# Late weight slabs asked for in steps: when a kernel's SyncE queue issues its streams of weights

## The chip, the cores and the metric

The kernel runs on one Trainium2 chip as one program on all 8 of its cores (cores 0 to 3 are one die, 4 to 7 the other). Each core has its own share of the rows and its own sample, and no core waits for another. The metric is the device time of the slowest core, in microseconds (us). Each core has five engines with a queue of instructions each: TensorE (PE; its weight loads appear as PEld), VectorE (DVE), ScalarE (ACT), GpSimd (POOL) and SyncE (SP). SP does no arithmetic here: it waits for semaphores and issues transfers, in the order in which they are written.

## The reference

One step of a decoder layer for a prompt of 512 rows and for 8 samples of one row each (each core takes 64 rows of the prompt and one sample), width 1024. A projection of the layer's input feeds two token mixers. One is a sliding-window softmax attention of 8 heads with three dilations. The other is a linear recurrence of 8 heads with a matrix state of 64 x 64:

```python
def step(S, inp):
    r_t, w_t, k_t, v_t, kk_t, a_t = inp
    sa = jnp.einsum('bhvk,bhk->bhv', S, -kk_t)
    S = S * w_t[:, :, None, :] + sa[..., None] * (kk_t * a_t)[:, :, None, :] + v_t[..., None] * k_t[:, :, None, :]
    return S, jnp.einsum('bhvk,bhk->bhv', S, r_t)
...
h, k_new, v_new, wkv_T = token_mixer(x, ...)          # ends with mixed @ w_out
x1 = layer_norm(ALPHA * x + h, ln1_g, ln1_b)
f, conv_T = conv_ffn(x1, ...)                         # w_ffn_in, conv of width 3, silu gate, w_ffn_out
y = layer_norm(ALPHA * x1 + f, ln2_g, ln2_b)
```

The output projection `w_out` (1024 x 1024) and the two matrices of the gated feed-forward (1024 x 5632 and 2816 x 1024) are the "late" weights; everything in this text turns on when they are fetched.

## The kernel before, in words

The program is written engine by engine, with the order of every queue by hand and one semaphore for each kind of event. Its stages are, in order of time: the projections of the input (to about 160 us of the profiled span); the recurrence in chunks of 128 rows, with attention worked off beside it (to about 277 us); the output projection with `w_out`; the first norm; the feed-forward; the second norm.

The recurrence needs the inverse of a triangular matrix for each of 4 blocks of 128 rows and 8 heads. Blocks are taken in two waves of two blocks (`w` = 0, 1), and each wave doubles the inverse over 6 levels, so that there are `STEPS` = 12 steps, numbered `i` = 0 to 11. In a step TensorE makes for both blocks (`k` = 0, 1) a "halving" (its end is counted in `q_ps`, two for each step), then a "doubling", then transposes of the inverse. VectorE masks and subtracts in between (`p_ready`, `xt_ready`) and ScalarE copies out (`x_ready`, 14 for each wave, of which the last two are the copies of the diagonals, L1002). The halving of the next to last step, `i` = 10, has 32 products for each block, that of the last step 16. Beside the steps `i` = 9 and 10 TensorE makes the rows' own scores from `kx` and `bx` (`sc_ps`). After the last step come the ends of the chain over the chunks, `y_ready`, and then the output projection.

The late weights come as 19 slabs of 128 x 4096 numbers of 4 bytes, 2 MB each: slabs 0 and 1 are `w_out`, 2 to 12 the first matrix of the feed-forward, 13 to 18 the second. Each is split by ScalarE into a high half (L1074, `s_hi`; slab 0 in four quarters at L1047) and by VectorE into a low half (`slab_lows`), and TensorE multiplies high by high, low by high and high by low. Slab 0 has a place of its own; slab `l` from 1 on lies in place `(l - 1) % 5`, of which three are in `raw` (they overlay the rooms of attention), one is `raw_late` and one `raw_last`. Slabs from 5 on are asked for when `slab_used` says that a place is free.

SP's queue around the change (L661 to L698): once attention's products are done (`a_pv`) it asks for slabs 0, 1, 2 and 3 in a row. It then waits for the end of the inverse (`xt_ready` at 24) and asks for slab 4; then it waits for the recurrence's output (`state_ready`, `y_ready`) and asks for `xo` (the rows of x for the norm's residual), the norm's gain and bias `lnp` (one row each, laid out 80 times), and `cstate` (the convolution's state); then come the outputs of the state and slab 5. VectorE waits for `xo` and `cstate` together (`xo_landed` at 32) ahead of the first norm, whose first instruction is L1634, and for `lnp` inside it:

```python
ve.wait_ge(xo_landed, 32)
norm(0, xo)
```

`room2` is one stretch of memory that holds `kx`, `vx`, `kkx`, `bx`, `attk` and `vatt` during the recurrence, in this order, and the norm's tiles later. `kkx` is read up to step 10 (`chain_rhs`); `kx` and `bx` are read last by the rows' own scores.

Of the kernel before, what the change touches and what calls it, by code (L numbers as in the profile page):

```python
# [16 lines left out]
D = 1024  # L17
# [15 lines left out]
NR = 80  # L33
# [6 lines left out]
NB = T // P  # L40
NLEV = 7
STEPS = NB // 2 * (NLEV - 1)
# [49 lines left out]
RAW = 3  # L92
# [51 lines left out]
def layer(nc, a):  # L144
    perm = ExitStack()

    def sem(name):
        return perm.enter_context(nc.semaphore(name))

    def sb(stack, name, shape, dt=F32):  # L150
        return stack.enter_context(nc.sbuf_tensor(name, shape, dt))
# [126 lines left out]
            first_low = first_slab  # L278
    r2c = ExitStack()
    xo = sb(r2c, "xo", [NR, D])  # L280
    z = sb(r2c, "z", [NC, D])
    x1 = sb(r2c, "x1", [NC, D])
    lnp = sb(r2c, "lnp", [NR, 2, D])
    x1_hi = sb(r2c, "x1_hi", [P, KT, NC], F32R)
    x1_lo = sb(r2c, "x1_lo", [P, KT, NC], F32R)
    cstate = sb(r2c, "cstate", [P, FT, 2])
# [54 lines left out]
    def slab_raw(l):  # L341

        return slab_place(l, first_slab, raw, raw_late, raw_last)
# [16 lines left out]
    def slab_size(l):  # L360
        return SLAB if l < N_LATE - 1 else SLAB * (FT - DOWN_K * (N_DOWN - 1)) // DOWN_K
# [87 lines left out]
    xo_landed = sem("xo_landed")  # L449
    ln1_landed = sem("ln1_landed")  # L450
# [62 lines left out]
    x_ready = sem("x_ready")  # L513
# [39 lines left out]
    q_ps = sem("q_ps")  # L553
# [7 lines left out]
    sc_ps = sem("sc_ps")  # L561
# [40 lines left out]
    def _(sp):  # L602
# [63 lines left out]
        def slab(l):  # L666
            n = slab_size(l)
            if l == RING:

                sp.wait_ge(slab_used, 1)  # L670
            if l > RING:

                sp.wait_ge(slab_used, l - RING + 1)
            sp.dma_start(slab_raw(l)[:, 0:n], a["late"][l, :, 0:n]).then_inc(slab_landed[(l - 1) % RING if l else RING], 16)

        for l in range(RAW + 1):
            slab(l)

        sp.wait_ge(xt_ready, 2 * STEPS)
        slab(RAW + 1)  # L680

        sp.wait_ge(state_ready, NB)
        sp.wait_ge(y_ready, 1)
        sp.dma_start(xo[:, :], a["xo"]).then_inc(xo_landed, 16)
        for k, n in enumerate(("ln1_g", "ln1_b")):
            sp.dma_start(lnp[:, k, :], a[n].broadcast_to([NR, D])).then_inc(ln1_landed, 16)
        sp.dma_start(cstate[:, :, :], a["cstate"]).then_inc(xo_landed, 16)
        for p in range(2):
            sp.dma_start(a["wkv_out"][rows(p)], s0[rows(p), :, rows(p)]).then_inc(outs, 16)
# [1784 lines left out]
```

## Time and profile before

| | |
|---|---|
| time, median of 3 runs | 401.08 us (399.36 to 402.98) |
| the profiled execution | 402.7 us, its longest span 400.9 us (core 2) |
| spans of the 8 cores | 393.5 to 400.9 us |
| PE, PEld, DVE, ACT, POOL busy on core 2 | 95%, 75%, 70%, 53%, 5% of the span |
| DMA on core 2 | 61.82 MB, 154 GB/s over the span |
| chain that ended last | PE 82%, DVE 8%, ACT 5%, DMA 3% |

The profile is of one execution and of its slowest core, core 2, unless another is named. The granted clock is the share of TensorE's full clock of 2.4 GHz that it was given: 1.00 is that, 0.50 is 1.2 GHz. "issue" in the chain and behind an instruction is time in which the engine waited for nothing that the profile shows. The DMA rows tell packets of ordinary transfers (queue q1) apart from packets that carry instructions (q8 and q14). Times in a row are us from the start of that core's span, and the cores' zero points are their own.

### The profile page before, as it was taken

How to read it: one execution, taken by the hardware profiler on the slowest of the kernel's cores; microseconds unless marked ns; L12 is line 12 of the kernel's file. 1: busy time of each engine (PE TensorE's matmuls, PEld its weight loads, DVE VectorE, ACT ScalarE, POOL GpSimd, SP SyncE). 2: the span in 40 equal slices, each digit the busy share in tenths (PEclk: the TensorE clock that was granted, in tenths of full speed). 3: DMA queues.
4: the chain of work that ended last, by engine and by line, in shares of the span. 5: the costliest groups of instructions: out<-in, count | busy, mean ns of one | idle time of the engine just before them, and what ended most of it. 6: DMA issues, size and time to landing. Idle time of an engine off the chain costs nothing.

```text
span 400.9 us, 9168 instructions; the slowest of 8 cores (393.5 to 400.9 us)
## 1 busy us (share of the span) xinstructions
PE 380.5 (95%) x3917; PEld 302.0 (75%) x3917; DVE 282.0 (70%) x436; ACT 213.1 (53%) x305; POOL 20.8 (5%) x23
## 2 busy tenths in 40 slices
PE   7999999999999998899999999899988999999992
PEld 3899999999999886778688788798544555556550
DVE  1768963799775384687654767457889699989934
ACT  3576544464355354433425223527556999998801
POOL 0000000000000430100000010000200000000400
PEclk9999999999999999999999999859999999999997
DMA  7953143353020240101000019991967999999500
GB/s 219 321 239 106 56 157 109 125 200 100 23 90 2 73 121 15 30 15 30 15 2 2 16 25 350 335 320 61 285 213 251 323 333 348 339 330 337 220 2 27
DMA packets 11141, 61.82 MB, mean 154 GB/s; under 512 B 2774, under 2 KB 3186, under 8 KB 8156
## 3 DMA queue, kind: packets, MB, share of 16 engines
q1 hardware_dynamic: 11100, 61.23, 45.8%
q8 instruction: 31, 0.51, 0.5%
q14 instruction: 10, 0.08, 0.1%
HBM read 60.37 MB, written 0.85 MB: 153 GB/s over the span
## 4 chain that ended last, share of the span: by engine, by line
PE 82%; DVE 8%; ACT 5%; DMA 3%; issue 1%; SPq 1%; ACTq 0%; DVEq 0%
PE banks L1716 77%; DVE slab_lows L1179 3%; DMA w_raw<-in_w 3%; PE banks L1968 1%; ACT xx L994 1%; PE banks L2038 1%; PE banks L1929 1%; PE banks L2342 1%; ACT hu L1091 1%; DVE jtmp L1617 0%; DVE sscore L1376 0%; PE banks L1832 0%; SPq L612 0%; DVE off L1463 0%; DVE x L1182 0%
## 5 line engine op out<-in xcount | busy, mean ns | idle before, releaser
L1716 PE MATMUL banks<-x_hi,w_hi 128*128 128x258 f32 x272 | 76.5, 288 | 1.0 <-ACT x_hi L847 0.7
L1716 PE MATMUL banks<-x_lo,w_hi 128*128 128x258 f32 x272 | 76.5, 283 | 0.6 <-DVE x_lo L1179 0.6
L1716 PE MATMUL banks<-x_hi,w_lo 128*128 128x258 f32 x272 | 76.7, 284 | 0.0
L1716 PEld LDWEIGHTS banks<-x_hi,w_hi 128*128 128x128 f32 x272 | 50.6, 189 | 3.7 <-issue 2.3
L1716 PEld LDWEIGHTS banks<-x_lo,w_hi 128*128 128x128 f32 x272 | 51.4, 189 | 0.8 <-issue 0.7
L1716 PEld LDWEIGHTS banks<-x_hi,w_lo 128*128 128x128 f32 x272 | 51.3, 189 | 0.0
L1179 DVE TENSOR_TENSOR slab_lows<-raw,s_hi 128x3584 fp32r<-128x3584 f32 (+1 forms) x11 | 44.8, 4084 | 4.7 <-ACT s_hi L1074 4.3
L1074 ACT ACTIVATE s_hi<-raw 128x3584 fp32r<-128x3584 f32 (+1 forms) x11 | 36.8, 3357 | 2.1 <-DMA raw<-in_late 1.1
L1716 PE MATMUL banks<-s_hi,x_hi 128*67 128x512 f32 x77 | 32.9, 440 | 1.1 <-DVE slab_lows L1179 1.1
L756 ACT ACTIVATE w_hi<-w_raw 128x1024 fp32r<-128x1024 f32 x17 | 18.0, 1061 | 27.8 <-DMA w_raw<-in_w 27.7
L1716 PE MATMUL banks<-s_hi,x_lo 128*67 128x512 f32 x77 | 29.6, 397 | 0.0
L1179 DVE TENSOR_TENSOR w_lo<-w_raw,w_hi 128x1024 fp32r<-128x1024 f32 x17 | 20.7, 1225 | 9.7 <-ACT w_hi L756 9.3
L994 ACT ACTIVATE xx<-banks 128x256 f32<-128x256 f32 (+1 forms) x24 | 9.7, 403 | 19.4 <-PE banks L1968 18.7
L1716 PE MATMUL banks<-slab_lows,x_hi 128*67 128x512 f32 x49 | 18.3, 394 | 0.8 <-DVE slab_lows L1179 0.8
L1716 PEld LDWEIGHTS banks<-s_hi,x_hi 128*67 128x67 f32 x77 | 10.5, 137 | 10.7 <-issue 2.6
L776 ACT ACTIVATE pre<-banks 128x516 f32<-128x516 f32 x13 | 7.8, 603 | 18.8 <-PE banks L1716 18.7
L1716 PEld LDWEIGHTS banks<-s_hi,x_lo 128*67 128x67 f32 x77 | 10.6, 137 | 9.3 <-issue 3.2
L1716 PE MATMUL banks<-s_hi,h_hi 128*67 128x512 f32 x40 | 15.8, 396 | 0.0
L1716 PE MATMUL banks<-s_hi,h_lo 128*67 128x512 f32 x40 | 15.7, 393 | 0.0
L1716 PE MATMUL banks<-xx,at 64*64 64x64 f32 x640 | 12.1, 221 | 3.2 <-ACT xx L994 2.6
L1716 PEld LDWEIGHTS banks<-xx,at 64*64 64x64 f32 x640 | 10.5, 134 | 5.8 <-ACT xx L994 5.5
L1716 PEld LDWEIGHTS banks<-xt,pc_even 64*64 64x64 f32 x384 | 11.7, 135 | 3.6 <-issue 2.4
(356 smaller groups left out, 802.7 us busy)
## 6 DMA issues: line engine op xcount, KB each, us to landing
raw<-in_late SPq DMA_DIRECT2D x11, 2048.0 KB, 13.7
w_raw<-in_w SPq DMA_DIRECT2D x17, 512.0 KB, 3.3
raw_late<-in_late SPq DMA_DIRECT2D x3, 2048.0 KB, 12.3
raw_last<-in_late SPq DMA_DIRECT2D x3, 2048.0 KB, 13.0
own_raw<-in_w_qr SPq DMA_DIRECT2D x3, 1024.0 KB, 5.6
first_float<-in_late SPq DMA_DIRECT2D x1, 2048.0 KB, 8.7
abias<-in_abias SPq DMA_DIRECT2D x8, 132.0 KB
x_raw<-in_x SPq DMA_DIRECT2D x2, 512.0 KB, 8.6
```

The costliest lines, as they stand in the source:

```text
L756: ac.activation(w_hi[:, s % W_RING, :], w_raw[:, s % W_RING, :], ACT.Copy).then_inc(w_hi_ready, 1)
L776: ac.activation(halves(out), banks[:, b:b + 2, 0:XH], ACT.Copy).then_inc(in_copied, 1)
L994: ac.activation(out, made, ACT.Copy).then_inc(x_ready, 1)
L1074: ac.activation(slab_high_half(l)[:, 0:n], slab_raw(l)[:, 0:n], ACT.Copy).then_inc(slab_hi, 1)
L1091: ac.activation(zq[:, :], z[:, :], ACT.Square, bias=lst[:, 1:2], accum_out=lst[:, 2:3]).then_inc(sqrt_done, 1)
L1179: return ve.tensor_tensor(out, a0, a1, op)
L1716: return pe.matmul(out, l, r, start=start, stop=stop)
L1929: ins = pe.transpose(banks[:, tok_bank(n, i), quarter(c)], x[:, c, token(n)], ident)
L1968: ins = pe.transpose(banks[:, 2 * k + i // 2, (i % 2) * P:(i % 2) * P + P], xt[:, k, quarter(i)], ident)
L2038: ins = pe.transpose(banks[:, 5, n * OT:(n + 1) * OT], probs[:, h % 2, token(n)], ident[0:OT, 0:OT])
L2342: ins = pe.transpose(banks[:, 4 + i % 2, j * NC:(j + 1) * NC], hu[:, i % 2, quarter(j)], ident[0:NC, 0:NC])
```

## The change

Only SP's queue and the order of tiles in `room2` change; every other engine's instructions stay as they are. Slab 0 is asked for where it was. Slab 1 waits until `q_ps` has counted 22 halvings, which is the end of the halving of step 10 for both blocks. Slabs 2 and 3 wait for `x_ready` at 28, the last copy of the diagonals. Behind a wait for both score products (`sc_ps` at 2), `xo` and the two rows of `lnp` are then asked for, and after them slab 4 with its wait for the end of the inverse as before. `cstate`, the outputs of the state and slab 5 stay where they were. Because `xo` and `lnp` may now land before the recurrence ends, `lnp` is laid next to `xo`, so that both lie in the former rooms of `kx` and `vx`.

```diff
     xo = sb(r2c, "xo", [NR, D])
+    lnp = sb(r2c, "lnp", [NR, 2, D])
     z = sb(r2c, "z", [NC, D])
     x1 = sb(r2c, "x1", [NC, D])
-    lnp = sb(r2c, "lnp", [NR, 2, D])
...
-        for l in range(RAW + 1):
+        slab(0)
+
+        sp.wait_ge(q_ps, 2 * (STEPS - 1))
+        slab(1)
+        sp.wait_ge(x_ready, 14 * (NB // 2))
+        for l in range(2, RAW + 1):
             slab(l)
-
-        sp.wait_ge(xt_ready, 2 * STEPS)
-        slab(RAW + 1)
-
-        sp.wait_ge(state_ready, NB)
-        sp.wait_ge(y_ready, 1)
+        sp.wait_ge(sc_ps, 2)
         sp.dma_start(xo[:, :], a["xo"]).then_inc(xo_landed, 16)
         for k, n in enumerate(("ln1_g", "ln1_b")):
             sp.dma_start(lnp[:, k, :], a[n].broadcast_to([NR, D])).then_inc(ln1_landed, 16)
+
+        sp.wait_ge(xt_ready, 2 * STEPS)
+        slab(RAW + 1)
+
+        sp.wait_ge(state_ready, NB)
+        sp.wait_ge(y_ready, 1)
         sp.dma_start(cstate[:, :, :], a["cstate"]).then_inc(xo_landed, 16)
```

## Rows read from the trace of the kernel before

**Rows 1.** Table of cores: span, mean granted clock.

```profile
core 1: 393.8 us, clock 0.994
core 2: 400.9 us, clock 0.978
core 3: 396.7 us, clock 0.992
core 4: 398.8 us, clock 0.982
core 6: 396.7 us, clock 0.994
```

**Rows 2.** Chain of waits of core 2, 250 to 260 us: start, length, what.

```profile
254.64 1.47 issue
```

**Rows 3.** Windows, core 2: engines' busy us (instructions), then granted clock, DMA share, GB/s.

```profile
253.00:256.00 3.00, 1.60 (x34) 1.22 (x32) 2.33 (x4) 2.71 (x6) 0.00 (x0) 1.00 1.04 284
...
258.00:260.00 2.00, 2.00 (x17) 1.78 (x17) 0.00 (x0) 0.60 (x1) 0.00 (x0) 0.50 0.83 328
```

**Rows 4.** Timeline of PE: core 1; core 3 (three rows); core 4; core 6 (two).

```profile
247.01 1.54 PE L1716 MATMUL banks<-xx,at 64*64 64x64 f32 x64
...
251.39 0.33 PE L1716 MATMUL banks<-xx,at 64*64 64x64 f32 x3 [1.84 <-issue]
...
256.77 1.11 PE L1716 MATMUL banks<-xx,off 64*64 64x64 f32 x29
258.50 0.33 PE L1716 MATMUL banks<-xx,off 64*64 64x64 f32 x3 [0.62 <-issue]
...
251.12 0.42 PE L1716 MATMUL banks<-xx,at 64*64 64x64 f32 x3 [1.73 <-issue]
...
250.73 0.33 PE L1716 MATMUL banks<-xx,at 64*64 64x64 f32 x3 [0.89 <-issue]
...
258.40 0.33 PE L1716 MATMUL banks<-xx,off 64*64 64x64 f32 x3 [1.17 <-issue]
```

**Rows 5.** The page: instructions of each engine; packets and MB of the code queue.

```profile
PE 380.5 (95%) x3917; PEld 302.0 (75%) x3917; DVE 282.0 (70%) x436; ACT 213.1 (53%) x305; POOL 20.8 (5%) x23
...
q8 instruction: 31, 0.51, 0.5%
```

**Rows 6.** DMA queues of core 3, 248 to 250 us: packets, MB, share.

```profile
q8 instruction: 1, 0.02, 5.9%
```

**Rows 7.** DMA issues, us to landing: core 1 (one row), core 3 (three rows).

```profile
first_float<-in_late SPq DMA_DIRECT2D x1, 2048.0 KB, 8.7
...
first_float<-in_late SPq DMA_DIRECT2D x1, 2048.0 KB, 11.0
...
raw_late<-in_late SPq DMA_DIRECT2D x1, 2048.0 KB, 13.0
...
cstate<-in_cstate SPq DMA_DIRECT2D x1, 22.0 KB, 4.8
```

**Rows 8.** Timeline of SP's issues, core 3.

```profile
241.03 0.35 SPq L674 DMA_DIRECT2D first_float<-in_late  x1
...
262.90 0.33 SPq L674 DMA_DIRECT2D raw_late<-in_late  x1
274.51 0.33 SPq L684 DMA_DIRECT2D xo<-in_xo  x1
...
275.82 0.43 SPq L687 DMA_DIRECT2D cstate<-in_cstate  x1
```

**Rows 9.** Timeline of core 3: diagonals, copies of slabs 2 and 3, norm, x1.

```profile
257.24 2.57 ACT L1002 ACTIVATE xf<-xt 64x512 f32<-64x512 f32 x4
...
275.40 6.29 ACT L1074 ACTIVATE s_hi<-raw 128x3584 fp32r<-128x3584 f32 x2
...
284.68 0.68 DVE L1634 SCALAR_TENSOR_TENSOR z<-xo,banks 67x512 f32<-67x512 f32 x1 [1.30 <-PE banks L1716]
...
289.17 0.46 PE L2300 MATMUL banks<-cst,x 67*128 67x67 f32 x4 [0.25 <-DVE x L1182]
```

More of the change, by code:

```diff
@@ L674, in slab @@
             sp.dma_start(slab_raw(l)[:, 0:n], a["late"][l, :, 0:n]).then_inc(slab_landed[(l - 1) % RING if l else RING], 16)
-        for l in range(RAW + 1):
+        slab(0)
[3 more added lines that the diff above has]
+        for l in range(2, RAW + 1):
             slab(l)
+        sp.wait_ge(sc_ps, 2)
+        sp.dma_start(xo[:, :], a["xo"]).then_inc(xo_landed, 16)
+        for k, n in enumerate(("ln1_g", "ln1_b")):
+            sp.dma_start(lnp[:, k, :], a[n].broadcast_to([NR, D])).then_inc(ln1_landed, 16)
         sp.wait_ge(xt_ready, 2 * STEPS)
@@ L683, in _ @@
         sp.wait_ge(y_ready, 1)
-        sp.dma_start(xo[:, :], a["xo"]).then_inc(xo_landed, 16)
-        for k, n in enumerate(("ln1_g", "ln1_b")):
-            sp.dma_start(lnp[:, k, :], a[n].broadcast_to([NR, D])).then_inc(ln1_landed, 16)
         sp.dma_start(cstate[:, :, :], a["cstate"]).then_inc(xo_landed, 16)
```

## The prediction, made before the changed kernel ran

> **What bounds the kernel now.** I read the table of cores first [rows 1]. The time is that of the slowest core, and the cores fall into three kinds: an early kind that ends near 394 us (core 1), a late kind at 396.7 (cores 3 and 6), and two, cores 4 and 2, at 398.8 and 400.9 with the two lowest mean clocks, 0.982 and 0.978. The profiled execution took 402.7 us, 1.8 above its longest span; it lies 1.6 above the median of the three runs, 401.08. Whatever brings core 2 down moves the time only as far as the next slowest core: 400.9 to 398.8, and without core 4 to 396.7.
>
> Then the chain of waits of core 2: in the last level of the second wave's inverse there is an "issue" piece of 1.47 us, in which TensorE waits for nothing the profile shows [rows 2]. The windows of the same core say what follows it: the granted clock is 1.00 up to 256 us and 0.50 two microseconds later [rows 3], that is 1.2 in place of 2.4 GHz.
>
> Third, the timeline of TensorE on the other cores [rows 4]. It shows such a gap at the same products: gap A before the last 3 of the 64 products that halve step 10, gap B before the last 3 of the 32 of step 11. Late cores have both (core 3: 1.84 and 0.62; core 6: 0.89 and 1.17), core 4 has A with 1.73 and no B, core 2 has B with 1.47, and on core 1, an early one, the 64 run through in 1.54. From the 3 after A to the 29 before B, the first and last of six rows, are 128 products, and the page has 31 packets of 16 KB on the code queue for 3917 products, one for every 126 [rows 5]: the gaps are places where the next 16 KB of code is missing. The DMA queues show it late on core 3: the packet runs between 248 and 250 us, just before products resume at 251.39 [rows 4, 6]. TensorE loads code while slabs 0 to 3, asked for together from 241.03 [rows 8], fill the engines. The clock fell after core 2's B and, by its mean of 0.982, on core 4. It did not fall after core 3's A, the longest of all, nor on core 6, whose gaps stay under 1.2.
>
> **The change part by part.** The Trainium skill, Runtime: NRT & Kernel Launch, section Instruction fetch mechanics, says that code comes in 16 KiB blocks fetched while the current one executes and that crossing a block is mostly hidden. The gaps disagree here: 0.62 to 1.84 us are not hidden. By the page there is nothing to gain and the time stays at the median.
>
> *Slab 1 behind 22 halvings.* The 22nd halving ends three products after gap A, so the request for the block that B lacks goes out before slab 1 does, on engines that slab 0 has left. Term: minus B, 1.2 on core 6, 0.6 on core 3, 1.5 on core 2. After the gap come TensorE's own fillers and the doubling, so all of it lies on the path. Bounds: 0 (slab 0 still in flight at the request) and 1.47; I take the full gap, because slab 1 cannot precede the request.
>
> *Slab 0 alone.* A's request still meets slab 0, which nothing moves. On a late core slab 0 lands 11.0 us after its request, on an early one 8.7 [rows 7]; I put the 2.3 us down to the other cores' slabs and to the three queued behind it, which the change takes out of this stretch; that moves the code packet earlier. Bounds: 0 and the whole gap. I take three quarters, 1.4 on core 3, 1.3 on core 4 and 0.7 on core 6: a relief of 2.3 us would exceed each gap, but slab 0's own data stays ahead of the packet.
>
> *Clock.* With B gone and A under 0.5, no gap that was followed by a drop is left. Core 2 regains 400.9 - 393.8 = 7.1, of which some 0.8 is its longer gap, so 6.3 for the drop; core 4 regains 398.8 - 396.7 = 2.1 plus the 0.6 of B that core 3 pays and it does not, 2.7 [rows 1, 4].
>
> *The waits on SP.* Slab 1 starts about 9 us later, slabs 2 and 3 some 18 (after the diagonals end, 257.24 + 2.57 = 259.81 on core 3 [rows 9]), and behind them come xo, the two lnp rows and slab 4 with its own wait; each issue takes 0.4 us, so slab 4 is asked for no later than now, at 262.90. But the queue then holds three slabs and 0.98 MB, and cstate, whose issue stays behind y_ready at 275.82 [rows 8], lands last. Four slab intervals from slab 0's landing (241.03 + 11.0) to slab 4's (262.90 + 13.0) make 23.9 us, 6.0 each. Landing of cstate after the diagonals: first slab 8.7 to 11.0, two more 12.0, the norm's rows 2.8 (0.98/2.1 of a slab) to 3.4 (alone, from xo's request at 274.51 to cstate's landing at 275.82 + 4.8, they take 6.1, less the 2.7 by which a first slab's 8.7 exceeds an interval), in all 23.5 to 26.4. What is due: ScalarE's copies of slabs 2 and 3 begin 15.6 and 18.7 us after the diagonals [rows 9], the slabs land after 8.7 to 11.0 and 14.7 to 17.0, hidden; slab 1 is copied before slab 2 and asked for 9 us sooner than it, and slab 4 is copied only behind the norm, both hidden. The norm's first addition waits for xo and cstate together and begins 284.68 - 259.81 = 24.87 after the diagonals [rows 9], 24.25 once core 3's B is gone. So **the next thing late is cstate**: a wait between 0 and 2.2 us. I take 1.1, the middle, since both ends of the first slab's landing are seen on one chip. Behind this wait VectorE queues the whole norm, and TensorE, which has fillers up to 0.25 us before it gets x1 [rows 9], waits for that. The rooms of xo and lnp cost nothing: the last reader of kx is the score product that SP waits for, and vx is read before it. GpSimd's copy of cstate slips by the same amount; its reader comes a slab product later.
>
> **Sum**, ends of cores: core 6: 396.7 - 0.7 - 1.2 + 1.1 = 395.9. Core 3: 396.7 - 1.4 - 0.6 + 1.1 = 395.8. Core 4: 398.8 - 2.7 - 1.3 + 1.1 = 395.9. Core 2: 400.9 - 6.3 - 1.5 + 1.1 = 394.2 at most. The slowest, 395.9, plus 1.8 outside the span gives **397.7 us**, 5.0 under the profiled execution and 0.8% under the median.
>
> **Rivals.** *1, gap A stays whole.* Slab 0 is in flight at A's request, and the queue behind it may not matter. For: whether 8.4 MB are queued or 2.1, the request comes behind slab 0. Against: on an early core, where slab 0 lands 2.3 us sooner, the 64 products run through [rows 4, 7], so A goes with slab 0's end. A rule for this rival stands in the Trainium skill, DMA: Bandwidth & Descriptors, section Queues, rings and completion order: an engine takes turns between queues packet by packet, typically 9 to 17 descriptors at a time. By that rule a request would wait out the slab in flight and no more, and the late packet of core 3 agrees. With A whole, a late core still gets a clock drop now and then: core 4 ends at 398.8 - 0 + 1.1 = 399.9, time 401.7; without the drop core 3 at 396.7 - 0.6 + 1.1 = 397.2, time 399.0. Chance 0.22.
> *2, no wait at the norm and A wholly gone.* cstate lands at 23.5. Core 6 then ends at 396.7 - 0.9 - 1.2 = 394.6, core 4 at 398.8 - 2.7 - 1.7 = 394.4, time 396.4. For: the slabs run at 6.0 us each now with every core streaming. Chance 0.28.
> *3, slower: the norm waits long and the clock falls there.* cstate late by 2.2 leaves TensorE idle for 2.4, longer than the 1.47 after which core 2's clock fell; with its drop of 6.3 core 6 ends at 395.9 - 1.1 + 2.2 + 6.3 = 403.3, time 405.1. It decides once wait and drop together exceed 4.5 us (a core end of 399.3, the median's). Against: a gap of 1.84 passed without a drop. Chance 0.10.
> *4, the change does not do what it says: the gaps are not the slabs' doing.* The code is late for another cause, gaps and drops stay, and the time is the median's 401.1 to the profiled 402.7. For it: A appears on some cores only, with slabs in flight on all. Against: those are the cores on which slab 0 lands late. Chance 0.05.
> The forecast keeps 0.35.
>
> **How the numbers follow.** A measurement of this kernel can tell about 1% from no change, here 397.1. Below it lie rival 2 and a fifth of the forecast, 0.35. Above 405.1 lies rival 3 where its price is full or more, 0.07. The rest, 0.58, is within 1%. The range reaches below rival 2 by the 1 us to which I know its terms, and above to the first outcome of rival 1: 395.4 to 402.0. The forecast's own range, with the wait anywhere between its bounds, is 396.6 to 398.8.
>
> **What would show it.** On the changed kernel: no "issue" gap over 0.3 us after the 29th of the 32 halving products of step 11 on any core; gap A under 0.8 on late cores (about 0.5 forecast); a clock of 1.00 from 240 to 290 on every core; slab 1's landing before slab 2 is asked for; at the norm's first addition an idle stretch of VectorE named for DMA of cstate, about 1.1 us on late cores and less on early ones. The prediction is wrong if B survives (then the code waits for something else), if the clock still falls on a core, or if the norm's wait passes 2.5 us.

## The result and the profile after

The changed kernel takes 403.35 us (median of 18 runs) and the kernel before, on the same chip, 403.57 (18 runs); in some runs of either one die's clock stays low, which raises the medians, most that of the kernel before, and without those the ratio is **1.007, 95% interval 1.0047 to 1.0093**. The change costs 0.7%. The forecast was 397.7, range 395.4 to 402.0: the time lies above the range, and on the other side of no change. The profiled execution took 403.25 us.

The table of cores answers [rows 1]: early cores end where they did, near 394, and late ones, at 395.8 to 398.8 there (core 2, an early one with a drop of the clock, at 400.9), at 399.4 to 401.5.

```profile
core 0: 400.2 us, clock 0.983
core 1: 393.3 us, clock 0.995
...
core 4: 393.7 us, clock 0.996
...
core 7: 401.5 us, clock 0.983
```

The timeline of TensorE on core 7, the slowest, answers [rows 4, 9] (start, length, line, what, idle time before it and what ended it).

```profile
248.52 1.15 PE L1722 MATMUL banks<-xx,at 64*64 64x64 f32 x61
250.83 0.33 PE L1722 MATMUL banks<-xx,at 64*64 64x64 f32 x3 [1.16 <-issue]
...
256.21 1.18 PE L1722 MATMUL banks<-xx,off 64*64 64x64 f32 x32
...
283.89 3.60 PE L1722 MATMUL banks<-cst 128*128 128x512 f32 x8
292.71 1.37 PE L2306 MATMUL banks<-cst,x 67*128 67x67 f32 x8 [5.22 <-DVE x L1188]
```

The 32 products of step 11 run through in one row: gap B is gone, here and on all eight cores. Gap A is left on this core at 1.16 us; on the eight cores it is 0.69, 0.47, 0.41, 0, 0, 0.36, 0 and 1.16. The new thing is in the last row: where core 3 waited 0.25 us ahead of x1 [rows 9], TensorE now stands for 5.22. On the late cores 0, 3, 5 and 7 it stands for 4.94, 4.54, 3.97 and 5.22 us, on the early cores 1, 2, 4 and 6 for 0.58, 0.59, 0.95 and 2.53.

The chain of waits of core 7 from 268 us on, where [rows 2] had shown TensorE's own "issue", and then the waits of VectorE on the same core at 280 to 300 us (us in total, times, longest):

```profile
273.06 15.37 DMA cstate<-in_cstate
...
288.46 1.31 DVE z L1640 x4
...
292.71 1.37 PE banks L2306 x8
294.08 6.08 PE banks L1722 x14
```

```profile
DVE z L1640 <- DMA cstate<-in_cstate: 6.5, 1, 6.5
```

The first addition of the norm is released by cstate, which was asked for at 273.06 and took 15.37 us. The DMA issues of core 7 (KB each, us from issue to landing) answer [rows 7]:

```profile
raw_late<-in_late SPq DMA_DIRECT2D x1, 2048.0 KB, 24.5
...
xo<-in_xo SPq DMA_DIRECT2D x1, 320.0 KB, 16.4
lnp<-in_ln_g SPq DMA_DIRECT2D x1, 320.0 KB, 16.0
lnp<-in_ln_b SPq DMA_DIRECT2D x1, 320.0 KB, 17.9
...
cstate<-in_cstate SPq DMA_DIRECT2D x1, 22.0 KB, 15.4
```

Slab 4 took 13.0 and cstate 4.8 us in [rows 7]; they take 24.5 and 15.4. SP asks for slab 4 at 263.45, so it lands at 287.95, and the 22 KB of cstate half a microsecond behind it. Counted from the end of the diagonals, as the forecast did, cstate lands at 24.6, 24.6, 24.9 and 26.5 us on the early cores and at 28.9, 28.5, 27.9 and 29.2 on the late ones.

The windows of core 7 answer [rows 3] (busy us of PE, PEld, DVE, ACT and POOL with their instructions, granted clock, DMA share, GB/s):

```profile
287.00:290.00 3.00, 0.49 (x2) 0.00 (x0) 1.51 (x5) 0.00 (x0) 0.23 (x1) 1.00 1.05 369
290.00:293.00 3.00, 0.29 (x3) 0.30 (x4) 2.54 (x5) 1.54 (x3) 0.00 (x0) 0.85 1.01 333
293.00:296.00 3.00, 3.00 (x13) 1.92 (x12) 1.89 (x4) 2.19 (x4) 0.00 (x0) 0.50 0.95 393
296.00:299.00 3.00, 3.00 (x6) 1.16 (x6) 3.00 (x1) 1.91 (x1) 0.00 (x0) 0.52 0.77 330
```

TensorE is idle for most of six microseconds, and behind that its clock is 0.50, 1.2 in place of 2.4 GHz. So it goes on cores 0, 3, 5, 6 and 7. At the inverse the clock stays at 1.00 on every core of this execution.

### The profile page after: what moved, and what is told of

It reads as the page before. It is cut to its first block, busy times and chain, and to the rows that moved or that the text cites. A ratio compares the mean times of both kernels' runs of the same rounds, so it can differ in the third digit from the quotient of the medians.

```text
span 401.5 us, 9168 instructions; the slowest of 8 cores (393.3 to 401.5 us)
## 1 busy us (share of the span) xinstructions
PE 376.8 (94%) x3917; PEld 298.3 (74%) x3917; DVE 278.8 (69%) x436; ACT 212.9 (53%) x305; POOL 18.2 (5%) x23
## 4 chain that ended last, share of the span: by engine, by line
PE 80%; DMA 7%; ACT 5%; DVE 4%; issue 1%; SPq 1%; ACTq 0%; DVEq 0%
PE banks L1722 76%; DMA cstate<-in_cstate 4%; DMA low_up<-in_low_up 3%; PE banks L1974 1%; ACT xx L1000 1%; PE banks L2044 1%; PE banks L2348 1%; PE banks L1935 1%; ACT hu L1097 1%; SPq L612 1%; DVE z L1640 1%; DVE sscore L1382 0%; PE banks L1838 0%; DVE off L1469 0%; DVE z L1188 0%
## 5 line engine op out<-in xcount | busy, mean ns | idle before, releaser
L1722 PE MATMUL banks<-x_hi,w_lo 128*128 128x258 f32 x272 | 77.6, 286 | 0.0
L1722 PE MATMUL banks<-s_hi,x_hi 128*67 128x512 f32 x77 | 34.3, 462 | 0.0
L1097 ACT ACTIVATE hu<-z,lst 67x1024 f32<-67x1024 f32 x2 | 2.3, 1148 | 23.7 <-DVE lst L1644 23.7
## 6 DMA issues: line engine op xcount, KB each, us to landing
raw_last<-in_late SPq DMA_DIRECT2D x3, 2048.0 KB, 15.4
```

The costliest lines, as they stand in the source:

```text
L1097: ac.activation(zq[:, :], z[:, :], ACT.Square, bias=lst[:, 1:2], accum_out=lst[:, 2:3]).then_inc(sqrt_done, 1)
L1722: return pe.matmul(out, l, r, start=start, stop=stop)
```

## The experiments

The theories under test: **Q**, cstate is late because of its place in the queue, behind slab 4's 2 MB. **S**, the norm's rows, moved ahead of slab 4, hold the queue. **R**, the transfers starve whatever their order. Beside them stood two questions on gap A and on the clock. All runs stand in one table; a ratio is to runs of the kernel before on the same chip, gaps and landings are those of each kernel's profiled execution, "none" is no gap over 0.3 us on any core, "cstate" is its landing after the diagonals on the eight cores. The kernel before had a median of 400.65 us beside e1 to e4, 400.22 beside f1 to f4 and 400.21 beside g1 to g4.

| kernel | ratio to before | largest gap A | largest gap B | cstate | slowest span |
|---|---|---|---|---|---|
| before | 1 | 1.84 | 1.47 | 20.8 to 27.9 | 400.9 |
| changed | 1.007 [1.005, 1.009] | 1.16 | none | 24.6 to 29.2 | 401.5 |
| e1 cstate behind xo | 0.994 [0.991, 0.997] | 2.06 | none | 17.2 to 20.2 | 398.8 |
| e2 rows moved only | 1.000 [0.995, 1.004] | 1.43 | 0.90 | 19.7 to 22.8 | 397.6 |
| e3 steps only | none (two times: 404.0, 417.6) | 1.51 | none | 26.4 to 29.8 | 402.1 |
| e4 more fillers | 1.005 [1.002, 1.009] | 1.57 | none | 24.6 to 28.7 | 400.5 |
| f1 e1, slab 0 in quarters | 0.998 [0.994, 1.002] | 1.78 | none | 16.9 to 20.8 | 398.8 |
| f2 before, slabs 0 to 3 in quarters | 1.002 [0.997, 1.007] | 1.43 | 1.61 | 23.3 to 28.8 | 400.5 |
| f3 e1, one step | 0.997 [0.994, 1.001] | 1.97 | none | 14.0 to 18.1 | 400.2 |
| f4 distinct rows | 1.006 [1.004, 1.008] | 1.45 | none | 24.8 to 28.8 | 398.9 |
| g1 f3, slab 0 in halves | 0.996 [0.994, 0.998] | none | none | 18.4 to 22.4 | 395.4 |
| g2 e1, slab 0 in halves | 0.997 [0.995, 0.999] | none | none | 18.1 to 21.1 | 397.4 |
| g3 f3, slab 0 behind the gaps | 1.004 [1.001, 1.006] | none | none | 21.0 to 24.6 | 398.9 |
| g4 gain and bias last | one time, 402.1 | 2.00 | none | 22.4 to 25.8 | 400.3 |

### Where cstate stands in the queue: e1, e2, e3

e1 is the changed kernel with cstate in the room of `bx`, asked for behind `xo`:

```diff
         sp.dma_start(xo[:, :], a["xo"]).then_inc(xo_landed, 16)
+        sp.dma_start(cstate[:, :, :], a["cstate"]).then_inc(xo_landed, 16)
...
         sp.wait_ge(y_ready, 1)
-        sp.dma_start(cstate[:, :, :], a["cstate"]).then_inc(xo_landed, 16)
```

> The changed kernel with cstate asked for right behind xo, ahead of the norm's gain and bias and of slab 4. Theory Q (cstate's place in the queue): in the changed kernel cstate lands 28 to 29 us after the diagonals on four cores because three slabs, the norm's rows and slab 4 are ahead of it; moved ahead of slab 4 it lands with xo, at 278 to 279 us, about 4 us before it is due, so the norm waits for nothing, the 4.5 to 5.2 us gaps of TensorE ahead of x1 go, and with them the clock's drop at 291 us; all cores end at 393 to 396, time 395.5 to 398. Theory R (transfers on those cores starve, small ones above all, whatever the order): cstate still lands past 283, a wait of 1 us or more stays at the norm, time 399 or more.

The waits of VectorE on core 3 of e1, at 280 to 300 us:

```profile
DVE z L1640 <- PE banks L1722: 1.4, 2, 1.3
```

The norm's addition waits for TensorE's products again and begins 23.98 to 24.01 us after the diagonals on every core: that is the undisturbed due time, where the forecast had 24.25. One line moved takes the ratio from 1.007 to 0.994. Theory Q holds and R falls, though the median, 398.7, lies above Q's 395.5 to 398. Gap A stays, at up to 2.06 us, and the clock falls behind it on cores 3 and 7.

e2 keeps all four slabs where they were before and moves only the rows; e3 keeps the steps and puts the rows back behind `y_ready`:

```diff
 # e2, against the kernel before (three lines that stood behind y_ready)
+        sp.wait_ge(sc_ps, 2)
+        sp.dma_start(xo[:, :], a["xo"]).then_inc(xo_landed, 16)
+        for k, n in enumerate(("ln1_g", "ln1_b")):
+            sp.dma_start(lnp[:, k, :], a[n].broadcast_to([NR, D])).then_inc(ln1_landed, 16)
         sp.wait_ge(xt_ready, 2 * STEPS)
...
 # e3, against the changed kernel (three lines that stood ahead of slab 4)
         sp.wait_ge(y_ready, 1)
+        sp.dma_start(xo[:, :], a["xo"]).then_inc(xo_landed, 16)
+        for k, n in enumerate(("ln1_g", "ln1_b")):
+            sp.dma_start(lnp[:, k, :], a[n].broadcast_to([NR, D])).then_inc(ln1_landed, 16)
```

> The kernel before with only the norm's rows moved ahead of slab 4; slabs 0 to 3 asked for in a row as before. Theory Q: the four slabs are done by 270 us, cstate has at most 1 MB and part of slab 4 ahead of it, lands before 281 and the norm does not wait; code gaps A and B stay as in the kernel before (0.6 to 1.8 us on late cores) with its clock drops, time 399 to 410 like the kernel before. Theory S (it is the norm's rows, 80 reads of one row in front of a slab, that hold the queue up): the norm waits 2 us or more here too.

> The changed kernel with the norm's rows asked for where they were, behind y_ready together with cstate; slabs 1 to 3 in steps as changed. Theory Q: the same bytes lie ahead of cstate, only in another order, so the norm waits 4 to 6 us on late cores and the clock falls there, time 402 to 405. Theory S: slab 4 lands earlier without the rows ahead of it, the wait shrinks to under 2 us, time under 400. Both: gap B gone.

The longest wait of VectorE on core 5 of e2 and on core 1 of e3, both at 276 to 292 us:

```profile
DVE z L1636 <- PE banks L1718: 1.5, 2, 1.3
```

```profile
DVE z L1639 <- DMA cstate<-in_cstate: 6.5, 1, 6.5
```

The rows' move alone makes no wait and no difference in time; the steps alone make the whole wait, on every core, with TensorE idle for 2.4 to 5.8 us ahead of x1. S falls. What is late is anything that stands behind a slab which the steps have pushed back; the changed kernel left cstate there. e3 has no ratio, so it is read by its profile alone.

### What the idle time costs beside the wait: e4

TensorE's fillers ahead of x1 are raised from 4 to 9, so that it stays busy through the wait:

```diff
-WARM_START, WARM_LN, WARM_CHAIN = 5, 4, 3
+WARM_START, WARM_LN, WARM_CHAIN = 5, 9, 3
```

> The changed kernel with 9 in place of 4 filler products in each of its two runs of fillers ahead of the norm's transposes, so that TensorE is busy through most of the wait (5 more at about 0.45 us, or 10 if they count twice: 2.2 to 4.5 us). Theory D (the clock's drop at 291 us follows from TensorE's idle stretch and costs about 3 us on late cores): no drop after the norm, late cores end at 397.5 to 399, early cores lose up to 4 us (397), time 399 to 401. Theory N (the drop has another cause or costs nothing): the drop stays or its going changes nothing, time 402 or more.

The timeline of TensorE on core 0 of e4; the same core of the changed kernel stood for 4.94 us here:

```profile
283.47 7.03 PE L1722 MATMUL banks<-cst 128*128 128x512 f32 x16
290.94 0.47 PE L2306 MATMUL banks<-cst,x 67*128 67x67 f32 x4 [0.45 <-DVE x L1188]
```

No core's clock falls behind the norm, and from x1 to the end core 0 takes 107.7 us in place of 108.7. Little of that difference is the drop's. Cores 3, 5 and 6 of e3, which had the drop too, take only 107.8 to 108.0 us from x1 to the end. And the fourth of VectorE's low halves behind x1 (`slab_lows`) begins 27.1 us behind it on undisturbed cores and 27.4 to 27.5 on cores 0, 3 and 7 of the changed kernel, whose clock is back by then: the drop cost 0.3 us. What it took came out of another wait, since undisturbed TensorE stands 1.9 us for these low halves behind x1 and on those three cores not at all. The rest of core 0's loss comes later, with the slabs (see g1). So theory D is right on what makes the drop and wrong on its price of 3 us; the median, 402.2, is the one of theory N.

The wait itself is unchanged (cstate at 24.6 to 28.7), and the fillers now hold up early cores too, where x1 began 0.4 to 2.3 us late and now begins 3.9 late. So the ratio hardly moves, 1.005.

### Do the rows hold the queue after all: f4, g4

f4 fills `lnp` from 80 different rows of the late weights, in place of one row read 80 times, so it leaves out the norm's gain and bias; g4 asks for `lnp` behind cstate:

```diff
 # f4
-            sp.dma_start(lnp[:, k, :], a[n].broadcast_to([NR, D])).then_inc(ln1_landed, 16)
+            sp.dma_start(lnp[:, k, :], a["late"][k, 0:NR, 0:D]).then_inc(ln1_landed, 16)
...
 # g4 (two lines that stood ahead of slab 4)
         sp.dma_start(cstate[:, :, :], a["cstate"]).then_inc(xo_landed, 16)
+        for k, n in enumerate(("ln1_g", "ln1_b")):
+            sp.dma_start(lnp[:, k, :], a[n].broadcast_to([NR, D])).then_inc(ln1_landed, 16)
```

> The changed kernel with the two tiles of the norm's gain and bias filled from 80 different rows of late's memory in place of one row read 80 times; it leaves out the norm's gain and bias, so its numbers are others, the work and the bytes are the same. Theory H: 80 reads of one row of memory are slow, and hold up everything behind them in the queue; then lnp's two transfers and slab 4 land earlier, cstate 2 to 4 us earlier (diagonals + 22 to 26 us in place of 24.6 to 29.2), and TensorE's idle time ahead of x1 falls from 4 to 5 us on the late cores to 2 or less. Theory Q (cstate's place behind slab 4's 2 MB): cstate lands at the diagonals + 24 to 29 us as in the changed kernel, and TensorE idles 4 to 5 us on the late cores.

> The changed kernel with the two rows of the norm's gain and bias (0.66 MB) asked for behind cstate, in place of ahead of slab 4. Theory I (the forecast's interval of 6.0 us for one slab was too short for this stretch, the rows cost what their bytes cost): cstate lands 1.9 to 2.5 us earlier than in the changed kernel, at the diagonals + 22.5 to 27. Theory W (the rows themselves are slow and hold the queue): it lands 4 us or more earlier, at + 20 to 24.5, and slabs 3 and 4 follow each other at 6 us. In both the norm then waits for the rows instead.

VectorE on core 0 of f4, and on core 5 of g4:

```profile
DVE z L1640 <- DMA cstate<-in_cstate: 4.4, 1, 4.4
```

```profile
DVE x L1188 <- DMA lnp<-in_ln_b: 2.5, 1, 2.5
DVE z L1640 <- DMA cstate<-in_cstate: 2.3, 1, 2.3
```

f4: cstate lands 0.6 us sooner in the mean of the eight cores, 1.2 on the late ones, where TensorE still idles 2.7 to 4.9 us. Theory H had 2 to 4 us sooner and an idle time of 2 or less, and falls: one row read 80 times is not the main cause, though a share of about 1 us on late cores is not ruled out. g4: without the 0.66 MB of `lnp` ahead of it cstate lands 2 us sooner in the mean of the early cores (22.4 to 24.0), as the bytes say, but over 3 us sooner on late ones (24.8 to 25.8). Theory I is right on the early cores; on the late ones the answer lies between I and W. Slab 3 still lands 6.8 to 7.6 us behind slab 2, and slab 4, with xo's 0.33 MB between, 6.6 to 9.0 behind slab 3, not 6.0. Two waits then share what one had.

### What makes gap A: f1, f2, g1, g2, g3

f1 and f2 ask for slabs in four quarters of their columns, f1 slab 0 of e1, f2 slabs 0 to 3 of the kernel before (there `PIECED` is (0, 1, 2, 3)):

```diff
+PIECED = (0,)
...
-            sp.dma_start(slab_raw(l)[:, 0:n], a["late"][l, :, 0:n]).then_inc(slab_landed[(l - 1) % RING if l else RING], 16)
+            for q in range(4 if l in PIECED else 1):
+                x = slice(q * SLAB // 4, (q + 1) * SLAB // 4) if l in PIECED else slice(0, n)
+                sp.dma_start(slab_raw(l)[:, x], a["late"][l, :, x]).then_inc(slab_landed[(l - 1) % RING if l else RING], 16)
```

> The kernel e1 (cstate asked for right behind xo) with slab 0 asked for as four transfers of 512 KB, one for each quarter of its columns, in place of one of 2 MB; everything else as in e1. In e1 gap A is left at 0.6 to 2.1 us on seven cores, with a clock drop behind the two largest. Theory P: the request for the next block of TensorE's program waits for the one transfer that its DMA engine is in the middle of; then a transfer a quarter as long leaves a quarter of the wait, gap A falls to 0.5 us or less on every core, the drops behind it vanish, and the median is 0.3 to 1.5 us under e1's ratio (about 0.990 of the kernel before). Theory T: it shares the engines' and the memory's rate with all that is queued, or waits behind all of it; then gap A stays at 0.6 to 2.1 us on most cores and the ratio at 0.994. Cost of three more issues on SP: about 1.5 us of SP's time while it waits for nothing, no time at the end.

> The kernel before with slabs 0 to 3 asked for as before, all behind the same wait, but each as four transfers of 512 KB (sixteen in all for four). No step is added and no row is moved. Theory P (the code request waits for the transfer in flight alone): gaps A and B fall to 0.5 us or less on every core although 8 MB stand in the queue, the clock stays at 1.00 from 240 us on, and the ratio is 0.990 to 0.996. Theory T (it shares the rate with, or stands behind, all that is queued): gaps A and B stay as in the kernel before (0.9 to 2 us on half the cores) and the ratio is 0.997 to 1.003.

TensorE on core 2 and core 0 of f1, and on core 4 of f2:

```profile
250.97 0.46 PE L1725 MATMUL banks<-xx,at 64*64 64x64 f32 x3 [1.78 <-issue]
...
247.10 1.28 PE L1725 MATMUL banks<-xx,at 64*64 64x64 f32 x64
```

```profile
256.93 0.33 PE L1719 MATMUL banks<-xx,off 64*64 64x64 f32 x3 [1.61 <-issue]
```

Early cores of f1 have a gap A of at most 0.34 us; late ones keep 1.23 to 1.78, with drops behind it on three of the four. f2 keeps both gaps. It also makes cstate late on some cores, which no theory had said. A shorter transfer does not let the code through: theory P falls. Neither is it all that is queued that the code stands behind, since on core 4 of f2 the products resume at 256.93, and the pieces of slabs 1 to 3 go on landing until 272.09. The other half of theory T, that the code shares the engines' rate with what is queued, is not ruled out.

f3 asks for slabs 1 to 3 at one point:

```diff
-        slab(1)
-        sp.wait_ge(x_ready, 14 * (NB // 2))
-        for l in range(2, RAW + 1):
+        for l in range(1, RAW + 1):
             slab(l)
```

> The kernel e1 with the second step left out: slabs 1 to 3 are all asked for behind 22 of the 32 halving products of step 11, in place of slab 1 there and slabs 2 and 3 behind x_ready. If the second step is what starves the norm's rows (the queue is filled too late by it), slabs 2 and 3, and so xo and cstate, land 1 to 4 us earlier; e1's norm already waits for nothing, so the ratio stays within 0.003 of e1's 0.994. Gap B stays at zero if only the transfers of the stretch before the 29th product decide it, and comes back at 0.3 to 0.9 us if slabs 2 and 3 in the queue do.

Gap B stays away on all eight cores and cstate lands 2.6 us sooner than in e1 in the mean. For gap B the step behind `x_ready` bought nothing, and it cost cstate those 2.6 us; whether the changed kernel without it would have had no wait was not run. Gap A is 0 to 1.97, as slab 0 is asked for where it always was.

g1 is f3, g2 is e1, with slab 0 in two halves, of which ScalarE copies one in step 10 and the other behind the diagonals; g3 is f3 with all of slab 0 behind the 22 halvings and ScalarE's four copies of it behind the diagonals:

```diff
 # g1, g2
-        slab(0)
+        h = slice(0, SLAB // 2), slice(SLAB // 2, SLAB)
+        sp.dma_start(slab_raw(0)[:, h[0]], a["late"][0, :, h[0]]).then_inc(slab_landed[RING], 16)
         sp.wait_ge(q_ps, 2 * (STEPS - 1))
+        sp.dma_start(slab_raw(0)[:, h[1]], a["late"][0, :, h[1]]).then_inc(slab_landed[RING - 1], 16)
...
 # g3
-        slab(0)
-
         sp.wait_ge(q_ps, 2 * (STEPS - 1))
-        for l in range(1, RAW + 1):
+        for l in range(RAW + 1):
```

> The kernel f3 (one step, cstate behind xo) with slab 0 asked for in two halves of 1 MB: the first, which ScalarE copies in step 10, where slab 0 was, the second, which it copies behind the diagonals, at the head of the step behind 22 halvings. Theory L (gap A is as long as bytes are left in flight when the code request arrives): f1's quarters left 2 MB asked for and late cores kept A at 1.2 to 1.8 us; with 1 MB asked for A is 0.5 us or less on every core, no clock drop follows it, late cores end at 394.5 to 395.5, and the median is 396 to 397.5, a ratio of 0.988 to 0.993. Theory M (any transfer under way delays the request, however much is left): A stays at 1 to 2 us on late cores and the ratio at 0.994 to 0.998. In both cstate lands at the diagonals + 15 to 21 us and the norm waits for nothing.

> The same two halves of slab 0 in the kernel e1, so with slabs 2 and 3 behind x_ready as in the changed kernel. By theory L gap A is 0.5 us or less here too, and what differs from g1 is the place of slabs 2 and 3 alone: cstate lands 3 us later than in g1 (diagonals + 18 to 22), still ahead of +24, so the two ratios agree within 0.003. By theory M A stays at 1 to 2 us on late cores in both.

> The kernel f3 with all of slab 0 behind the 22 halvings, ahead of slabs 1 to 3, and ScalarE's four copies of it together behind the diagonals. No slab is under way in gap A's stretch. If slabs in flight are what makes gap A, it is 0.3 us or less on every core, early or late, with no drop; if not, it stays at 1 to 2 us on late cores. The price: slab 0 lands at 257 to 260, ScalarE's copies end at the diagonals + 4 to 6 us in place of + 2, which ScalarE's next copy (nu) just hides on early cores and late cores pay with 0 to 2 us; the median is 396 to 399, ratio 0.990 to 0.998.

The cores of g1; then TensorE on its slowest core, 3; then ScalarE on core 1 of g3:

```profile
core 0: 394.6 us, clock 0.991
core 1: 392.8 us, clock 0.995
...
core 3: 395.4 us, clock 0.989
...
core 7: 392.9 us, clock 0.996
```

```profile
248.47 1.16 PE L1722 MATMUL banks<-xx,at 64*64 64x64 f32 x64
...
255.31 1.18 PE L1722 MATMUL banks<-xx,off 64*64 64x64 f32 x32
```

```profile
260.73 3.90 ACT L1047 ACTIVATE first_high<-first_float 128x1024 fp32r<-128x1024 f32 x4 [1.67 <-issue]
...
281.49 3.20 ACT L1075 ACTIVATE s_hi<-raw 128x3584 fp32r<-128x3584 f32 x1 [3.26 <-DMA raw<-in_late]
```

With 1 MB asked for, or none, both gaps are gone on every core, early or late, and no clock falls at the inverse or the norm. Gap A is slab 0's doing. The packet of code that A lacks (one of 16 KB on the code queue) starts 3.3 to 4.1 us ahead of step 10's halving in g3, 2.1 to 2.8 ahead in g1 and from 1.4 ahead to 0.8 behind in the changed kernel and e1. So 1 MB delays the code too, by some 1.5 us, but TensorE needs it only later. Theory M falls with its gap of 1 to 2 us; theory L's gap of 0.5 us or less came out, but that the delay goes by the bytes left is shown by these three amounts alone.

g3 shows the price of taking all of slab 0 away: ScalarE waits 1.67 us for it on core 1 (the row names no releaser, but slab 0 lands at 260.66) and 3.26 for slab 3 behind it, x1 to the end takes 107.7 to 111.1 us, and the ratio, put at 0.990 to 0.998, is 1.004. L's sizes were too good, though: it had g1 at a median of 396 to 397.5 and a ratio of 0.988 to 0.993, and g1 took 398.3 and 0.996, with cstate up to 1.4 us past the 21 expected. In g2, with the second step, cstate lands no later than in g1 (19.9 and 20.1 in the mean), where 3 us had been expected.

Cores 0, 3 and 6 of g1, late ones, take 108.2 to 108.8 us from x1 to the end, the others 107.6 or 107.7. There the feed-forward waits for slabs. ScalarE's copy of one on core 6, then that slab's transfer, issued at 313.37:

```profile
328.15 3.20 ACT L1080 ACTIVATE s_hi<-raw_last 128x3584 fp32r<-128x3584 f32 x1 [0.61 <-ACT conv L1139]
```

```profile
raw_last<-in_late SPq DMA_DIRECT2D x1, 2048.0 KB, 14.7
```

The row names ScalarE's own work before, but the slab lands at 328.1. On this core eight copies in a row begin within 0.1 us of their slab's landing, on core 1 the same eight begin 1.0 to 4.4 us behind it. The steps push back the whole stream of slabs, and late cores pay for that again at the end (without steps it is 107.5 to 107.8 us on every core of the kernel before, up to 108.5 in e2).

e1, g1 and g2 are faster than the kernel before, and, ratio against ratio, by about 1% than the changed one; which of the three is best the intervals do not say. g1's twelve times span 397.2 to 399.8.

## Why the prediction was wrong

*Slab 1 behind 22 halvings*: right. Gap B is gone on all cores here and wherever slab 1 stands behind the wait, and it comes back in e2 and f2, where it doesn't. Only that slab 0 would have left the engines by then was wrong: on cores 0, 3, 5 and 7 it lands 0.8 to 1.5 us after the last three products of step 10 begin, and B is gone all the same.

*Slab 0 alone*: not borne out as a size. Three quarters of A were to go on late cores. Its four late cores had 0.69, 0, 0.36 and 1.16 us, but e1, e3, e4 and f3, whose queue is the same up to this point, have up to 2.06, 1.51, 1.57 and 1.97. What slabs 1 to 3 behind slab 0 add is small against what differs from one execution to the next. Rival 1's reading, that the request meets slab 0 whatever is queued behind it, is the better one. In the changed kernel, e1 and f1 the products resume between 0.4 us behind and 1.5 us ahead of slab 0's landing (250.83 and 251.62 on core 7; 250.89 and 250.94 on core 3 of e1), and in f1 they do so with slab 0 in four transfers. The Trainium skill, DMA: Bandwidth & Descriptors, section Queues, rings and completion order, has an engine take turns between queues packet by packet. By f1 and f2 the code's turn does not come sooner when transfers are a quarter as long; by g1 it is in time when 1 MB less is asked for.

*Clock*: right at the inverse in this execution, but not in general: behind a large gap A the clock still fell on some core of e1, e2, e4, f1, f2, f3 and g4. The price of such a drop held. From the start of step 10's halving to the norm's first addition an undisturbed core takes 33.9 us (g1, all cores). Core 2 of before took 41.9, of which gap B is 1.7 (its 1.47 and about 0.25 to start again, as core 1's 0.66 makes 0.9) and the drop 6.3, as forecast. That drop lasts 13 us; one of 7 us on core 3 of e1 cost about 3. But it was the drop of one execution: the runs of the kernel before beside e1 and beside g1 have medians of 400.65 and 400.2, not the 402.7 from which the sum set out, and g1, with no gap, wait or drop, gains under 2 us and not 5.

***The waits on SP* is the step that failed.** It had cstate landing 23.5 to 26.4 us after the diagonals, due at 24.25, a wait of 0 to 2.2, taken as 1.1. It landed 24.6 to 29.2 after them and was due at 24.0; the wait is 0.6 to 5.2. Its mechanism was named, with cstate last in the queue and the norm behind it; terms of its sum were too small. On core 0, where slab 2 is asked for as the diagonals end, the forecast's terms against what the landings show:

| | forecast, us | core 0 | core 1, an early one |
|---|---|---|---|
| first slab (2) | 8.7 to 11.0 | 9.6 | 7.5 |
| slab 3 | 6.0 | 8.7 | 7.9 |
| norm's rows | 2.8 to 3.4 | 3.8 | 4.2 |
| slab 4, then cstate | 6.0 | 6.8 | 4.9 |
| from the request of slab 2 | 23.5 to 26.4 | 28.9 | 24.5 |

The first slab took no more than forecast on any core (7.5 to 10.1 us). Too small was what follows it. Slab 3 and the rows belong together, as the rows' packets of 4 KB begin to move before slab 3 has landed (on core 0 from 273 us on, where it lands at 276.65): from slab 2's landing to the rows' it is 11.4 to 13.2 us on the eight cores, where the forecast had 8.8 to 9.4. e3, where the rows come behind slab 4, tells the two apart: slab 3 lands 6.9 us behind slab 2 and slab 4 7.2 behind slab 3 in the mean, not 6.0, and the rows with cstate take 4.1 to 5.3, not 2.8 to 3.4. Late cores lose on top of it with slab 4 and cstate (5.4 to 7.6 us, early ones 4.9 to 5.3).

The 6.0 us came from one late core of before, over a stretch in which slabs alone ran. The windows of core 0 and then of core 1 of the changed kernel show another stretch (columns as above):

```profile
258.00:261.00 3.00, 3.00 (x43) 2.93 (x40) 1.88 (x3) 2.31 (x3) 0.00 (x0) 1.00 0.45 153
...
273.00:276.00 3.00, 3.00 (x15) 1.80 (x14) 2.82 (x4) 2.99 (x1) 0.00 (x0) 1.00 0.91 255
```

```profile
257.00:260.00 3.00, 3.00 (x39) 2.93 (x38) 2.27 (x3) 1.96 (x2) 0.00 (x0) 1.00 0.75 224
...
270.00:273.00 3.00, 3.00 (x15) 1.90 (x14) 2.42 (x3) 1.92 (x3) 0.00 (x0) 1.00 1.00 221
```

In the first 3 us of slab 2 core 0, the late one, gets 153 GB/s and core 1, the early one, 224. Then, where packets of 4 KB are most of what moves, they get 255 and 221, with the engines busy 0.91 and 1.00 of the time. In the kernel before the same two cores moved 306 to 350 GB/s in every 3 us from 249 to 258. The Trainium skill, DMA: Bandwidth & Descriptors, section Bandwidth, gives a core some 358 GB/s when both cores of a pair stream. By that figure a slab would take 5.9 us, an estimate near the forecast's 6.0; the slabs-only stretch of before comes close to the figure, this stretch does not. So the forecast priced a queue that starts anew and moves rows by one that moved slabs alone. Why the rows, and the slabs beside them, go slowly is open: the repeated row is not the main cause (f4).

**Rival 3**, given 0.10, is what happened: a long wait at the norm, and the clock falling behind it. It had both sizes wrong, in opposite senses. The wait is 4.0 to 5.2 us on late cores, not 2.2; the drop costs 0.3 (cores 0, 3 and 7), not 6.3. The 6.3 came from a drop of 13 us at the inverse. Behind the norm VectorE is busy all of 296 to 299 us (the windows of core 7 above), and the 1.9 us that TensorE waits there for its low halves at the full clock are gone. So the kernel is slower by less than 1%, where rival 3 had 405.1.

The sum for core 7, by the trace: step 10's halving starts at 248.5; 33.9 us undisturbed, 0.9 that gap A costs (the rest of its 1.16 falls into a wait for VectorE) and 5.2 of wait make 288.5, the norm's start; 4.25 to x1 and 108.75 from there to the end make 401.5. Against the 395.9 forecast for a late core that is 5.6 more: about 4.1 from the wait, 0.4 from gap A, and 1.1 from behind x1, of which the drop is 0.3. The other 0.8 builds up over the last slabs, which the forecast had at nothing: five copies on core 7, from 59 us behind x1 on, begin within 0.1 us of their slab's landing, on core 1 0.3 to 2.8 us behind it.

**Rival 1** was right on gap A, but its 399.0 to 401.7 had no longer wait in it than the forecast. **Rival 2** needed cstate by 23.5; it landed so early on no core. **Rival 4** falls with g1 and g3: without slab 0 in flight the gaps are gone.

## What to carry to other kernels

When transfers are pushed back, find the last small one that shares their queue and that a whole stage waits for, and ask for it ahead of them: 22 KB behind 2 MB cost this change its whole gain. Look at the end of the stream too: what is pushed back at its head comes late at its tail. Price a landing from a stretch in which the queue starts empty and mixes sizes as it will, and for the slower cores by themselves. And set out from the median of several runs, core by core: a stall that one profiled execution shows on one core is not what the typical run pays.

## What the runs showed of the hardware

TensorE's next block of code came late on some cores of every run in which 2 MB had been asked for shortly before, in one transfer or in four (gaps of up to 2.06 us), and in time when it was 1 MB or nothing (g1, g2, g3: no gap on any of 24 cores). The Trainium skill, Runtime: NRT & Kernel Launch, section Instruction fetch mechanics, calls the crossing of a block mostly hidden; with the engines free these runs agree, with 2 MB ahead of the request they do not. What bounds the delay is open: with 8 MB asked for (f2) the products resumed with 15 us of transfers still to land.

A half clock costs what its place makes of it: at the inverse core 3 of e1 lost about 3 us to a drop of 7 us and core 2 of before 6.3 to one of 13, behind the norm cores 0, 3 and 7 of the changed kernel lost 0.3 to one of 7, as TensorE's wait for VectorE shrank by the rest.
